# Normalized activations taken straight out of PSUM, column by column, at three norms

## The chip, the cores and the metric

The kernel runs on one core of one Trainium2 chip. The metric is the time of one execution on the device in microseconds (us). Before the change the median of three runs is 930.62 us (930.31 to 931.87).

## The reference

Two transformer blocks over 256 tokens of width 1024 run one after the other: two layers of attention and a gated feed-forward network, then a mixer, a second feed-forward network and an output gate. The part that the change touches is this, three times (norm 1 before the first feed-forward network, norm 2 before the second attention, norm 3 before the second feed-forward network):

```
x = x + g * rms_norm(y, norm_g)
h = rms_norm(x, norm_g) * (1.0 + scale) + shift
... h @ w_in   (or h @ w_qkv)
```

## The kernel before, in words

Each engine has its own program, written out in order, and semaphores tie them together. Every fp32 product is made from fp32r matmuls on an upper part (`hi`, the value rounded) and a lower part (`lo`, value minus `hi`): hi*hi, hi*lo and lo*hi. ScalarE (ACT) writes the upper parts, VectorE (DVE) the lower ones, for the weights (`front_half`, `back_half`, L1317 and L1325; `front`, `back`, L1853 and L1860) as for the activations. Weights come in slabs of 128x2048, four slabs in a ring.

The tokens are two tiles (t = 0, 1) of 128, the 1024 columns two units (c = 0, 1, called s in the matmuls) of four blocks k of 128. So there are four parts: unit 0 (t 0, c 0), 1 (t 0, c 1), 2 (t 1, c 0) and 3 (t 1, c 1).

At a norm (`post_norm`, one on ACT, one on DVE) the work of a tile is: squares of y (`y_square`, L1345), y times its gain row (`y_gain`, L1964), update of x (`x_update`, L1975), squares of x (`x_square`, L1363), the root (`x_root`) and its reciprocal (L1984), x times it (L1987). TensorE (PE) then turns the tile into PSUM (`turn_scaled`, L902). For each unit, gain and shift are applied to the turned blocks: DVE takes blocks 0 and 1 (L1995), ACT blocks 2 and 3 (L1380), both into `yg` in SBUF; ACT copies the unit rounded to `h_hi` (L1390, inside `modulated`); DVE subtracts and writes `h_lo` (`lo_part`, L2007). At these norms both tiles are turned to the same places in PSUM, two blocks to a bank, so tile 1 can't be turned before tile 0 has been read.

PE multiplies in `first_two`: for each tile and unit eight matmuls with `h_hi` (L800 and L802, 512 columns each) after a wait for the whole unit, then four with `h_lo` (L808). The second tile is turned between the eight and the four of unit 1. Behind `first_two` comes a slab by `col_slab` or, at norm 2, `v_slab` (L738 to L740), for which ACT and DVE split the weights only after their `post_norm`, on ACT behind a load of the next activation table.

At the start, PE turns two small tables (`rowsA` with `c`, L936; `rel_rows`, L938), each behind the loads of its own rows. ACT then makes `c_act`, issues eleven small loads, and squares x; DVE sums the first modulation weights with `c_act` (L1875, L1879).

## Time and profile before

| | us |
|---|---|
| median of the runs | 930.62 |
| the profiled execution's own time | 930.76 |
| its span in the profile | 929.0 |
| PE busy | 900.5 |
| DVE busy | 691.6 |
| ACT busy | 513.0 |

The span runs from the first to the last instruction of the profiled execution; its own time is 1.76 us longer. Start times below count from the start of the span. The busy times show which engine is nearly full over the whole span; they don't show what a stage waits for.

### The profile page before, as it was taken

To read this page: it belongs to the slowest core of one execution; us is meant where nothing else is said; L and a number is where in the kernel's file an instruction comes from. 1 tells how busy PE (TensorE), PEld (TensorE's weight loads), DVE (VectorE), ACT (ScalarE), POOL (GpSimd) and SP (SyncE) were. 2 spreads that over 40 slices of the span, in tenths; PEclk is the share of its full clock that TensorE was granted. 3 is DMA by queue.
4 is the path that set the end of the run, shared out by engine and by line. 5 is a ranking of instruction groups with operands and counts; after the bars stand their busy time and mean duration, and the time that the engine had idled before them with its cause. 6 is when DMAs were issued, how large, how long until landed. Compare 5 with 4: busy or idle time off the path is not lost.

```text
span 929.0 us, 14108 instructions
## 1 busy us (share of the span) xinstructions
PE 900.5 (97%) x5676; PEld 807.2 (87%) x5676; DVE 691.6 (74%) x924; ACT 513.0 (55%) x811; POOL 19.0 (2%) x64
## 2 busy tenths in 40 slices
PE   5999999999999999999999999999999999999996
PEld 3999888999999979998798888898987999999875
DVE  5979987888888778989796655556896855555565
ACT  4556647544444387777864444444893744444464
POOL 3000000000000000000000000000000000000000
PEclk9999999999999999999999999999999999999999
DMA  9999962998897927674398655572444866556511
GB/s 338 365 368 348 362 218 93 385 382 316 288 340 247 322 97 233 224 249 154 128 366 284 190 193 185 181 215 91 137 152 165 273 193 193 191 189 228 184 46 46
DMA packets 130851, 212.74 MB, mean 229 GB/s; under 512 B 7793, under 2 KB 96994, under 8 KB 130786
## 3 DMA queue, kind: packets, MB, share of 16 engines
q1 hardware_dynamic: 128896, 206.46, 65.1%
q0 software_dynamic: 1504, 5.26, 1.8%
q8 instruction: 45, 0.74, 0.3%
q10 hardware_dynamic: 386, 0.12, 0.1%
q14 instruction: 20, 0.16, 0.0%
HBM read 210.75 MB, written 1.06 MB: 228 GB/s over the span
## 4 chain that ended last, share of the span: by engine, by line
PE 78%; DVE 11%; ACT 6%; issue 2%; DMA 2%; ACTq 0%; DVEq 0%
PE ps L738 23%; PE ps L739 23%; PE ps L740 23%; PE ps L800 2%; DVE w_lo L1860 2%; PE ps L802 2%; DVE ada_sum L1897 2%; DVE w_lo L1853 2%; DVE ada_sum L1879 2%; DMA raw<-in_moba_w_qkv 1%; PE ps L808 1%; ACT w_hi L1325 1%; ACT w_hi L1317 1%; ACT yg L1380 1%; PE ps L1020 1%
## 5 line engine op out<-in xcount | busy, mean ns | idle before, releaser
L738 PE MATMUL ps<-h_hi,w_hi 128*128 128x256 f32 x912 | 259.3, 284 | 0.0
L740 PE MATMUL ps<-h_hi,w_lo 128*128 128x256 f32 x912 | 258.1, 283 | 0.0
L739 PE MATMUL ps<-h_lo,w_hi 128*128 128x256 f32 x912 | 258.0, 283 | 0.0
L1317 ACT ACTIVATE w_hi<-raw 128x1024 fp32r<-128x1024 f32 x139 | 146.7, 1055 | 191.1 <-PE ps L740 174.9
L1853 DVE TENSOR_TENSOR w_lo<-raw,w_hi 128x1024 fp32r<-128x1024 f32 x139 | 170.0, 1223 | 110.2 <-ACT w_hi L1317 110.1
L738 PEld LDWEIGHTS ps<-h_hi,w_hi 128*128 128x128 f32 x912 | 174.9, 192 | 1.3 <-DVE w_lo L1867 0.2
L739 PEld LDWEIGHTS ps<-h_lo,w_hi 128*128 128x128 f32 x912 | 174.9, 192 | 1.1
L740 PEld LDWEIGHTS ps<-h_hi,w_lo 128*128 128x128 f32 x912 | 174.9, 192 | 0.0
L1860 DVE TENSOR_TENSOR w_lo<-raw,w_hi 128x1024 fp32r<-128x1024 f32 x139 | 169.4, 1218 | 0.7 <-ACT w_hi L1325 0.5
L1325 ACT ACTIVATE w_hi<-raw 128x1024 fp32r<-128x1024 f32 x139 | 145.6, 1048 | 5.9 <-DMA raw<-in_w_up 2.2
L738 PE MATMUL ps<-w_hi,o_hi 128*128 128x512 f32 x264 | 105.1, 398 | 1.5 <-DVE w_lo L1860 1.1
L739 PE MATMUL ps<-w_lo,o_hi 128*128 128x512 f32 x264 | 103.7, 393 | 0.0
L740 PE MATMUL ps<-w_hi,o_lo 128*128 128x512 f32 x264 | 103.6, 393 | 0.0
L738 PE MATMUL ps<-w_hi,h_hi 128*128 128x256 f32 (+1 forms) x280 | 94.5, 337 | 0.9 <-issue 0.9
L740 PE MATMUL ps<-w_hi,h_lo 128*128 128x256 f32 (+1 forms) x280 | 93.6, 334 | 0.0
L739 PE MATMUL ps<-w_lo,h_hi 128*128 128x256 f32 (+1 forms) x280 | 93.6, 334 | 0.0
L1897 DVE SCALAR_TENSOR_TENSOR ada_sum<-ada_raw,c_act,ada_sum 128x1024 f32<-128x1024 f32 x56 | 71.8, 1282 | 1.1
L738 PEld LDWEIGHTS ps<-w_hi,o_hi 128*128 128x128 f32 x264 | 50.1, 190 | 12.1 <-DVE w_lo L1860 1.5
L740 PEld LDWEIGHTS ps<-w_hi,o_lo 128*128 128x128 f32 x264 | 50.0, 189 | 10.7
L738 PEld LDWEIGHTS ps<-w_hi,h_hi 128*128 128x128 f32 x280 | 53.1, 190 | 6.7 <-issue 1.1
L739 PEld LDWEIGHTS ps<-w_lo,o_hi 128*128 128x128 f32 x264 | 50.0, 189 | 9.4
L739 PEld LDWEIGHTS ps<-w_lo,h_hi 128*128 128x128 f32 x280 | 53.1, 190 | 5.4
(340 smaller groups left out, 1240.5 us busy)
## 6 DMA issues: line engine op xcount, KB each, us to landing
ada_raw<-in_ada_w SPq DMA_DIRECT2D x32, 1024.0 KB, 8.7
raw<-in_ffn_w_in SPq DMA_DIRECT2D x52, 512.0 KB, 5.8
raw<-in_ffn_w_out SPq DMA_DIRECT2D x44, 512.0 KB, 6.2
raw<-in_ffn_w_in SPq DMA_DIRECT2D x72, 256.0 KB, 4.0
raw<-in_w_up SPq DMA_DIRECT2D x32, 512.0 KB, 4.6
raw<-in_w_down SPq DMA_DIRECT2D x32, 512.0 KB, 4.5
raw<-in_moba_w_qkv SPq DMA_DIRECT2D x24, 512.0 KB, 10.0
raw<-in_diff_w_qkv SPq DMA_DIRECT2D x20, 512.0 KB, 4.9
```

The lines of the kernel that those rows point to most:

```text
L738: T.matmul(out_ap, hi_s, hi_m, start=start, stop=False, skip_group_check=True)
L739: T.matmul(out_ap, hi_s, lo_m, start=False, stop=False, skip_group_check=True)
L740: return T.matmul(out_ap, lo_s, hi_m, start=False, stop=stop, skip_group_check=True)
L800: T.matmul(ps[:, banks[t]], h_hi[:, 4 * s + k, tokens(t)], wh[:, k], start=s == 0 and k == 0, stop=False, skip_group_check=True)
L802: T.matmul(ps[:, banks[t]], h_hi[:, 4 * s + k, tokens(t)], wl[:, k], start=False, stop=False, skip_group_check=True)
L808: last = T.matmul(ps[:, banks[t]], h_lo[:, 4 * s + k, tokens(t)], wh[:, k], start=False, stop=s == 1 and k == 3, skip_group_check=True)
L1317: A.activation(w_hi[:, n.place, FRONT], raw[:, n.raw_place, FRONT], ACT.Copy).then_inc(front_hi, 1)
L1325: A.activation(w_hi[:, n.place, BACK], raw[:, n.raw_place, BACK], ACT.Copy).then_inc(slab_hi, 1)
L1853: V.tensor_tensor(w_lo[:, n.place, FRONT], raw[:, n.raw_place, FRONT], w_hi[:, n.place, FRONT].bitcast(F32), ALU.subtract).then_inc(front_ ...
L1860: V.tensor_tensor(w_lo[:, n.place, BACK], raw[:, n.raw_place, BACK], w_hi[:, n.place, BACK].bitcast(F32), ALU.subtract).then_inc(slab_lo, 1)
L1879: V.scalar_tensor_tensor(out=ada_sum[:, c, cs], in0=part_place(m)[:, cs], scalar=c_act[:, k:k + 1], in1=ada_sum[:, c, cs], op0=ALU.mult, o ...
L1897: V.scalar_tensor_tensor(out=ada_sum[:, slot], in0=buffer[:, k], scalar=scalar, in1=ada_sum[:, slot], op0=ALU.mult, op1=ALU.add)\
```

## The change

At norms 1 to 3 (`DIRECT`), unit 0 of each tile has a new path. ACT reads its four turned blocks out of PSUM and writes each, with gain and shift, to `h_hi` (`hi_direct`), with a semaphore step after each. PE starts the two products of a block when that block is there. DVE makes the same four blocks for `yg`, in the order 2, 3, 0, 1: blocks 0 and 1 after ACT has read its second block, and ACT reads block 2 after DVE has done 2 and 3 (`t_half`). The DVE order changes: the y gain of tile 1, column half 1, moves ahead of unit 0; the lower part of unit 0 moves ahead of the blocks of unit 1; the lower part of unit 2 moves ahead of the blocks of unit 3. PE turns tile 1 after the lower products of unit 1.

Two pairs of load semaphores become one each, and both waits become one: `rel_rows` counts with `rowsA`, and the two rows for the output gate are waited for together (that part, near the end of the DVE program, and the renamed semaphores are left out below).

```diff
+DIRECT = (1, 2, 3)
+
+
+def begun(z, t, k):
+
+    return 6 * (z - 1) + 3 * t + k + 1
...
             queue.dma_start(rowsA[ROW_SUBLN:ROWS_A, :], diff_subln_g).then_inc(rowsA_loaded, 16)
-            queue.dma_start(rel_rows[:], rel_bias).then_inc(rel_loaded, 16)
+            queue.dma_start(rel_rows[:], rel_bias).then_inc(rowsA_loaded, 16)
...
                 for t in range(ST):
                     for s in range(2):
                         wh, wl = as_halves(w_hi[:, (n + s).place]), as_halves(w_lo[:, (n + s).place])
-                        pe.wait_ge(hi_ready, 4 * z + 2 * t + s + 1)
+                        direct = z in DIRECT and s == 0
+                        if not direct:
+                            pe.wait_ge(hi_ready, 4 * z + 2 * t + s + 1)
                         for k in range(4):
                             if t == 0 and k % 2 == 0:
                                 pe.wait_ge((front_lo, slab_lo)[k // 2], n.plus(s + 1))
+                            if direct and k < 3:
+                                pe.wait_ge(hi_begun, begun(z, t, k))
+                            elif direct:
+                                pe.wait_ge(hi_ready, 4 * z + 2 * t + 1)
                             T.matmul(ps[:, banks[t]], h_hi[:, 4 * s + k, tokens(t)], wh[:, k], start=s == 0 and k == 0,
                                      stop=False, skip_group_check=True)
                             T.matmul(ps[:, banks[t]], h_hi[:, 4 * s + k, tokens(t)], wl[:, k], start=False, stop=False,
                                      skip_group_check=True)
-                        if (t, s) == (0, 1):
+                        if (t, s) == (0, 1) and z not in DIRECT:
                             turn_second()
                         pe.wait_ge(h_ready, 4 * z + 2 * t + s + 1)
                         for k in range(4):
@@ -811,6 +823,8 @@
                             last.then_inc(slab_done, 1)
                     if t == 0:
                         last.then_inc(first_done, 1)
+                        if z in DIRECT:
+                            turn_second()
             def v_slab(n, meanwhile=None):
                 pe.wait_ge(front_lo, n.plus(1))
...
                 last.then_inc(tok_turned, 1)
             pe.wait_ge(ident_step, 2)
-            pe.wait_ge(rowsA_loaded, 48)
+            pe.wait_ge(rowsA_loaded, 64)
             T.transpose(ps[:, 0, 0:ROWS_A], rowsA[0:ROWS_A, :], ident[0:ROWS_A, 0:ROWS_A]).then_inc(tab_turned, 1)
-            pe.wait_ge(rel_loaded, 16)
             T.transpose(ps[0:HEADS, 1, 0:N_BUCKETS], rel_rows[:], ident[0:N_BUCKETS, 0:N_BUCKETS])\
                 .then_inc(rel_turned, 1)
...
                 unit = 2 * t + c
                 t_modulated(z, unit, t, c, gains, shift)
-                act.wait_ge(t_act_ready, 4 * z - 2 + unit + 1)
+                act.wait_ge(t_act_ready, 2 * z + t + 1)
                 act.wait_ge(t_ready, T_BASE[z] + unit + 1)
                 A.activation(h_part(h_hi, t, c), turned_tile(t, c), ACT.Copy).then_inc(hi_ready, 1)
+
+            def hi_direct(z, t, gains, shift):
+
+                act.wait_ge(turned, 4 * z + 2 * t + 1)
+                for k in range(4):
+                    if k == 2:
+                        act.wait_ge(t_half, 2 * (z - 1) + t + 1)
+                    A.activation(h_hi[:, k, tokens(t)], turned_to(z, t, k), ACT.Identity, bias=mods[:, shift, k:k + 1],
+                                 scale=gains[:, k:k + 1]).then_inc(hi_begun if k < 3 else hi_ready, 1)
             def first_copy(pair):
...
                 y_square(b, a, banks, slab, 1, 0)
                 y_square(b, a, banks, slab, 1, 1)
                 act.wait_ge(gain_ready, gains_done)
-                modulated(z, 0, 0, gains, shift)
+                hi_direct(z, 0, gains, shift)
                 y_root(b, 1)
                 modulated(z, 0, 1, gains, shift)
                 x_squares(z, 1)
-                modulated(z, 1, 0, gains, shift)
+                hi_direct(z, 1, gains, shift)
                 modulated(z, 1, 1, gains, shift)
             def tokens_out(n, banks, t):
...
             def t_modulated(z, unit, t, c, gains, shift):
                 dve.wait_ge(turned, 4 * z + unit + 1)
+                if c == 0:
+                    for k in range(2, 4):
+                        last = V.tensor_scalar(turned_tile(t, 0)[:, k], turned_to(z, t, k), gains[:, k:k + 1],
+                                               mods[:, shift, k:k + 1], ALU.mult, ALU.add)
+                    last.then_inc(t_half, 1)
+                    dve.wait_ge(hi_begun, begun(z, t, 1))
                 for f in range(2):
                     k = 4 * c + f
                     last = V.tensor_scalar(turned_tile(t, c)[:, f], turned_to(z, t, k), gains[:, k:k + 1],
...
             def lo_part(z, unit, t, c):
                 dve.wait_ge(hi_ready, 4 * z + unit + 1)
+                if z in DIRECT and c == 0:
+                    dve.wait_ge(t_half, 2 * (z - 1) + t + 1)
+                    dve.wait_ge(t_ready, T_BASE[z] + unit + 1)
                 V.tensor_tensor(h_part(h_lo, t, c), turned_tile(t, c), h_part(h_hi, t, c).bitcast(F32),
                                 ALU.subtract).then_inc(h_ready, 1)
...
                 x_inverse(z, 0)
                 y_variance(b, 1)
                 y_gain(b, banks, 1, 0)
+                y_gain(b, banks, 1, 1)
                 dve.wait_ge(gain_ready, gains_done)
                 turned_part(0)
+                low_part(0)
                 turned_part(1)
-                y_gain(b, banks, 1, 1)
-                low_part(0)
                 y_inverse(b, 1)
                 x_update(b, 1)
                 low_part(1)
                 x_inverse(z, 1)
                 turned_part(2)
+                low_part(2)
                 turned_part(3)
-                low_part(2)
                 low_part(3)
             def bank(n):
```

## Rows read from the trace of the kernel before

**Rows 1.** Page: busy time, share of the span, instructions.
```profile
PE 900.5 (97%) x5676; PEld 807.2 (87%) x5676; DVE 691.6 (74%) x924; ACT 513.0 (55%) x811; POOL 19.0 (2%) x64
```

**Rows 2.** Timeline of PE, norm 1: start, length in us, instruction, idle before.
```profile
140.28 1.04 PE L902 MATMUL ps<-ident,yg 128*128 128x128 f32 x8
142.58 0.50 PE L800 MATMUL ps<-w_hi,h_hi 128*128 128x512 f32 x1 [1.26 <-ACT h_hi L1390]
...
144.54 1.07 PE L808 MATMUL ps<-w_hi,h_lo 128*128 128x512 f32 x4
145.45 0.39 PE L800 MATMUL ps<-w_hi,h_hi 128*128 128x512 f32 x1
...
147.27 1.03 PE L902 MATMUL ps<-ident,yg 128*128 128x128 f32 x8
...
155.02 0.28 PE L738 MATMUL ps<-h_hi,w_hi 128*128 128x256 f32 x1
```

**Rows 3.** Timeline of ACT, norm 1.
```profile
140.98 0.19 ACT L1345 ACTIVATION_READ_ACCUMULATOR hid<-ps 128x1 f32 x1
141.07 0.80 ACT L1380 ACTIVATE yg<-ps,mods,gain 128x128 f32<-128x128 f32 x2
...
145.12 0.63 ACT L1363 ACTIVATE hid<-xt 128x512 f32<-128x512 f32 x1
...
150.10 0.63 ACT L1390 ACTIVATE h_hi<-yg 128x512 fp32r<-128x512 f32 x1
...
152.04 1.06 ACT L1317 ACTIVATE w_hi<-raw 128x1024 fp32r<-128x1024 f32 x1
```

**Rows 4.** Timeline of DVE, norm 1.
```profile
141.00 1.37 DVE L1995 TENSOR_SCALAR yg<-ps,gain,mods 128x128 f32<-128x128 f32 x4 [0.41 <-PE ps L902]
142.28 0.68 DVE L1964 TENSOR_TENSOR yg<-ps,grow 128x512 f32<-128x512 f32 x1
142.88 0.68 DVE L2007 TENSOR_TENSOR h_lo<-yg,h_hi 128x512 fp32r<-128x512 f32 x1
...
143.67 1.42 DVE L1975 SCALAR_TENSOR_TENSOR xt<-yg,rsy,xt 128x512 f32<-128x512 f32 x2
...
146.46 0.88 DVE L1987 TENSOR_SCALAR yg<-xt,rsx 128x512 f32<-128x512 f32 x2
147.91 1.37 DVE L1995 TENSOR_SCALAR yg<-ps,gain,mods 128x128 f32<-128x128 f32 x4 [0.56 <-PE ps L902]
...
153.14 1.23 DVE L1853 TENSOR_TENSOR w_lo<-raw,w_hi 128x1024 fp32r<-128x1024 f32 x1 [1.68 <-ACT w_hi L1317]
```

**Rows 5.** Lines L1380 and L1995 alone: shortest, median, longest in ns.
```profile
L1380 ACT ACTIVATE yg<-ps,mods,gain x24: 440/448/457, 141.1 to 460.4; 128x128 f32<-128x128 f32 x24
...
L1995 DVE TENSOR_SCALAR yg<-ps,gain,mods x24: 398/402/411, 141.0 to 459.7; 128x128 f32<-128x128 f32 x24
```

**Rows 6.** Timeline of PE, norm 2, behind first_two.
```profile
351.18 0.33 PE L930 MATMUL ps<-ident,silu_g 128*128 128x128 f32 x1 [0.58 <-ACT hid L1452]
```

**Rows 7.** Norm 3, timelines of DVE and PE behind first_two.
```profile
463.94 1.23 DVE L1853 TENSOR_TENSOR w_lo<-raw,w_hi 128x1024 fp32r<-128x1024 f32 x1 [1.68 <-ACT w_hi L1317]
...
465.82 0.28 PE L738 MATMUL ps<-h_hi,w_hi 128*128 128x256 f32 x1
```

**Rows 8.** Timeline of PE, the start.
```profile
6.02 0.41 PE L936 MATMUL ps<-ident,hid 105*128 105x105 f32 x1 [6.02 <-DMA hid<-in_diff_subln_g]
7.49 0.21 PE L938 MATMUL ps<-ident,rel_rows 32*8 32x32 f32 x1 [1.07 <-DMA rel_rows<-in_rel_bias]
```

**Rows 9.** Chain of waits in order of time: start, length, what.
```profile
47.11 13.27 DMA raw<-in_moba_w_qkv
```

**Rows 10.** Stretches: us, busy of PE, PEld, DVE, ACT, POOL, granted clock, DMA share, GB/s.
```profile
46.00:48.00 2.00, 2.00 (x19) 2.00 (x19) 2.00 (x2) 1.71 (x2) 0.00 (x0) 1.00 0.97 270
...
134.00:136.00 2.00, 2.00 (x7) 1.56 (x6) 1.37 (x6) 1.55 (x5) 0.00 (x0) 0.53 0.94 356
...
140.00:142.00 2.00, 1.32 (x10) 0.95 (x9) 1.59 (x5) 1.49 (x5) 0.00 (x0) 1.00 0.00 0
```

More of the change, by code:

```diff
@@ L415, in build @@
         gate_rows_loaded, row_step, row_ready = sem("gate_rows_loaded"), sem("row_step"), sem("row_ready")
-        final_row_loaded, brow_loaded = sem("final_row_loaded"), sem("brow_loaded")
+        final_rows_loaded, t_half = sem("final_rows_loaded"), sem("t_half")
         ident_step, const_ready, diag_zero = sem("ident_step"), sem("const_ready"), sem("diag_zero")
@@ L460, in build @@
         out_gained = sem("out_gained")
-        lru_in, inv_ready, rel_loaded, late_loaded = (
-            sem(n) for n in ("lru_in", "inv_ready", "rel_loaded", "late_loaded"))
+        lru_in, inv_ready, hi_begun, late_loaded = (
+            sem(n) for n in ("lru_in", "inv_ready", "hi_begun", "late_loaded"))
         lam_loaded, mod_step = sem("lam_loaded"), sem("mod_step")
@@ L663, in _ @@
             sp.wait_ge(mix_ready, 2)
-            sp.dma_start(grow[:], on_all(norm_final_g_2, 0)).then_inc(final_row_loaded, 16)
-            sp.dma_start(brow, on_all(b_ple_gate_2, 0)).then_inc(brow_loaded, 16)
+            sp.dma_start(grow[:], on_all(norm_final_g_2, 0)).then_inc(final_rows_loaded, 16)
+            sp.dma_start(brow, on_all(b_ple_gate_2, 0)).then_inc(final_rows_loaded, 16)
             load(Slab(MLP + 2 * UP_CHUNKS - 1), rows(w_down_2[0], UP_CHUNKS - 1), as_rows)
@@ L2604, in _ @@
             dve.wait_ge(x_rstd, 11)
-            dve.wait_ge(brow_loaded, 16)
-            dve.wait_ge(final_row_loaded, 16)
+            dve.wait_ge(final_rows_loaded, 32)
             def gate_in(j):
```

## The prediction, before the result was known

> **What bounds the kernel now.** The page's busy times come first: PE is busy for 97% of the span [rows 1], so a change gains only where PE stands still, and every microsecond that PE is made to wait is added to the end. The timeline of PE at a norm comes next [rows 2]. It shows one long gap, 1.26 us ahead of the first product of tile 0 (142.58), released by ACT's rounded copy. The other gaps of `first_two` are small: twelve products of a unit take 2.73 us, unit 1 begins at 145.45 and has its lower products done at 148.2 but for the turning of tile 1 (147.27) between them, and the slab behind `first_two` starts at 155.02. Counting 2.73 us back from there, unit 3 starts at 152.29. Then the timelines of ACT and DVE over the same 15 us [rows 3, 4], since what they have left to do when PE is served decides the next wait. The last work on them is not the norm: ACT's first piece of the next slab starts at 152.04, DVE's at 153.14 and ends at 154.37, and PE uses it at 155.02. That cover is 0.65 us; norm 3 has the same (463.94 + 1.23 = 465.17 against 465.82) [rows 7]. At norm 2 PE waits already, 0.58 us at 351.18 for ACT [rows 6].
>
> **Prices.** A semaphore from one engine is seen by the next some 0.04 to 0.05 us after the end of the instruction (ACT's copy ends at 142.53, PE starts at 142.58). DVE's 128x128 block lasts 0.40 us [rows 5]; four take 1.37 [rows 4], so they start 0.32 apart. ACT's lasts 0.45 [rows 5], two take 0.80 [rows 3]: 0.35 apart, and I use 0.34. A y gain lasts 0.68 and the next DVE instruction starts 0.60 after it (142.28, 142.88); `h_lo` also 0.68. The first matmul after a wait costs about 0.11 more (0.50 against 0.39), otherwise a 512-column product takes 0.228 (eight from 145.45 to 147.27) and four lower ones 0.91 (144.54 to 145.45) [rows 2]. That ACT's block has the same price with `h_hi` as its output no row shows. Its bounds are 0.34 a block (as into `yg`) and 0.63 (the 512-wide copy [rows 3]); I take 0.34, the same read of the same 128 columns. At 0.63 ACT's four blocks of a tile would take up to 4 x 0.29 = 1.2 us longer, at each norm.
>
> **Tile 0 (norm 1; turned blocks readable at 141.00).** DVE now first does the second y gain. It waits for ACT's last sum of squares (140.98 + 0.19 = 141.17) and runs from 141.21; the next starts at 141.81. Blocks 2 and 3: 141.81, 142.13, done 142.53. Blocks 0 and 1: 142.45, 142.77, done 143.17. ACT: blocks 0 and 1 at 141.07 and 141.41 (done 141.52, 141.87), block 2 only when DVE is through 2 and 3: 142.57, block 3 142.91, done 143.36. PE: block 0 at 141.57, 1.01 us earlier than 142.58; block 1 is over at 142.6; block 2 waits to 143.07; block 3 is over at 144.1; the lower part (DVE 143.40 to 144.09) is just there, and unit 0 ends at 145.05 instead of 145.45. Then unit 1: DVE starts its blocks behind that lower part, at 144.00 and 144.32, done 144.72; ACT's blocks 6 and 7 have long been ready, its copy runs 144.76 to 145.39; PE starts unit 1 at 145.44. It started it at 145.45. So the whole head start of tile 0 is spent waiting in front of unit 1: gain 0.
>
> **Tile 1.** DVE's update of x comes behind unit 1's blocks: 144.83 instead of 143.67 [rows 4], and ACT's second sum of squares starts when its second half is done, 146.29 instead of 145.12. From that square to DVE's scaling it is 1.34 us (145.12 to 146.46), so the scaled halves are ready at 148.11 and 148.51 instead of 146.94 and 147.34. PE has unit 1's upper products done at 147.37 and its lower ones at 148.28, then turns tile 1 at 148.28, 1.01 later than at 147.27. From the turning to the first read it is 0.64 us (147.27 to 147.91): 148.92. ACT blocks 0, 1: 148.92, 149.26; DVE 2, 3: 148.92, 149.24, done 149.64; ACT 2, 3: 149.68, 150.02, done 150.47. DVE waits for ACT's block 1 (149.71), then 0 and 1: 149.75, 150.07; lower part of unit 2: 150.51 to 151.20; blocks of unit 3: 151.11, 151.43, done 151.83. ACT's copy of unit 3 starts at 151.87; before, it started at 150.10. **It is 1.77 us later.** PE: unit 2 from 149.42 to 152.28 with short waits, unit 3 from 152.55 with all twelve products done at 155.4, against 155.02: 0.37 late.
>
> **Behind the norm.** All of ACT's and DVE's next work moves by the 1.77 us: ACT loads its table, splits the slab (152.04 becomes 153.81), DVE's lower part starts at 154.91, ends at 156.14, and PE waits to 156.19. Loss of norm 1: 156.19 - 155.02 = 1.17 us. Of these 0.37 is unit 3 and 0.80 the new wait for weights. Norm 3, with the same cover, the same 1.17. At norm 2 PE at 351.18 waits for an ACT instruction behind the same row of work, so all 1.77 us show. After each I add 0.05 for the restart of the array. Sum: 1.17 + 1.77 + 1.17 + 0.15 = 4.26 us. Nothing behind takes it back: PE is the engine without slack [rows 1], so a delay stays. The weights' loads start 1.77 us later too; four slabs in the ring hide that, and without them it would be at most the same 1.77 us once more.
>
> **The start.** The first table's turning (6.02) now waits for `rel_rows` too, which PE sees at 7.49: 1.47 us [rows 8]. Behind it queue `c_act`, ACT's eleven load issues and its squares, and DVE's sums. What hides it is the DMA queue: the load issued at 47.11 lands 13.27 us later [rows 9] and the engines are at a share of 0.97 in the stretch of the issue [rows 10], so a load issued 1.5 us later stands in a queue that never ran dry. Bounds 0 and 1.47; I take 0, nearest to that row. The added semaphore steps and the merged wait near the end: 0, the two rows are asked for long before they are used.
>
> 930.76 + 4.26 = 935.0 for an execution like the profiled one; the median lay 0.14 below it: **934.9 us**.
>
> **Clock.** At 140 to 142 us PE stood still for 1.26 us and the granted clock stayed at 1.00, while at 134 to 136 it was 0.53, behind a row of narrow fp32 matmuls [rows 10]. The change makes several gaps under 1 us out of one of 1.26, so by the row nothing falls. The Trainium skill's "TensorE: Matmul & The Clock Gate", Part 1 (what's actually happening), says that the array's clock is halved after it has been idle and that activity releases it. By that rule too a short gap is harmless, but more of them in a row speak against this change; if it fell, the sum would be that of rival 4.
>
> **The rivals.**
> 1. *Faster: the head start is kept.* If DVE's part fits into the time that PE now spends on unit 0, PE runs on from 141.57 without a gap, each norm gives 1.01 us, and the tail is as covered as before: 930.6 - 3 x 1.01 = 927.6 us. For it: PE needs unit 1 only 2.84 us after its first product, at 144.4, and ACT's side of unit 1 is ready at 144.2. Against it: DVE's program is in order, the second y gain can't start before 141.21, and unit 1's blocks not before 144.00. The point from which it decides is unit 1's copy done by 144.4, 1.0 us earlier than I have it. 0.09.
> 2. *No change: the tail is covered.* If the weights are ready when `first_two` ends (ACT late by less than 1.0 us), only the 0.37 remains at norms 1 and 3, and less than 1.0 at norm 2: 930.6 + 1.7 = 932.3 or less. For it: PE itself is late, which widens the cover to 1.02. Against: 1.77. 0.14.
> 3. *Worse: the start shows.* As forecast, with 1.47 us of the start on the path: 936.4. For it: DVE's chain leads up to the issue at 47.11. Against: the deep queue. 0.10.
> 4. *Worse: the clock falls* to its lower level (1.2 GHz) at the norms, as at 134 us: a product then takes some 0.2 us more, over a stretch like that one (some 8 products) 1.6 us, three times: 939.7. 0.04.
> The forecast itself: 0.63.
>
> **Range.** 931.6 to 937.2: below, rival 2 and part of its way to the forecast; above, rival 3 with a slower ACT block at one norm. Outside lie rival 1, rival 4 and the rest of slower blocks. A measurement can tell 0.2%, 1.86 us, from nothing: faster 0.09, same 0.14, slower 0.77.
>
> **What would show it.** Right: L800's first product about 0.6 us after the first read of the turned blocks instead of 1.6, but unit 1's first product still 5.1 to 5.2 us behind the turning's start; tile 1 turned 8.0 us behind tile 0 instead of 7.0; a wait of PE for L1853 of 0.7 to 0.9 us in front of L738 at norms 1 and 3, and one of about 1.1 us in front of L930 at norm 2. Wrong: unit 1 of tile 0 begins earlier than 5.0 us behind the turning, or L738 waits for nothing, or ACT's `hi_direct` blocks stand more than 0.4 us apart.

## The result, and the profile after

| | before | after |
|---|---|---|
| median of six runs each | 930.62 us (929.73 to 931.98) | 937.30 us (935.57 to 939.20) |
| profiled execution, its span | 930.76, 929.0 | 935.57, 933.7 |

The ratio is 1.0075, with a 95% interval of 1.0063 to 1.0087: the change costs 6.7 us, where 4.3 were forecast. The profiled execution of after is the fastest of its six, so the pair of profiles shows only 4.7. One execution in all that follows, of the kernel e9, took 1452.51 us at a mean granted clock of 0.576, where the kernel's eleven others took 930.83 to 934.58; it is left out of every comparison.

Where they lie is read from five fixed points of PE's timeline: the narrow matmuls with `ones` that close the stage of the start, the first turning of each norm (T), and the first product of the slab behind `first_two`.

| stretch | before | after | difference |
|---|---|---|---|
| start to `ones` | 129.61 | 130.77 | +1.16 |
| `ones` to T1 | 10.67 | 9.07 | -1.60 |
| norm 1, T to slab | 14.74 | 16.19 | +1.45 |
| norm 2, T to attention's turning | 16.86 | 18.92 | +2.06 |
| norm 3, T to slab | 14.74 | 16.19 | +1.45 |
| all other stretches | | | +0.18 |

Of the +0.18, 0.08 lie behind norm 3, where the merged wait for the rows of the output gate is; 0.11 lie between norms 1 and 2. So the merged wait costs next to nothing, and the ring of slabs hides the later loads, both as forecast.

The -1.60 is the clock and no part of the change. Stretches of before and after (us; busy time of PE, PEld, DVE, ACT, POOL; granted clock, share of the DMA engines, GB/s); the stretch from 134 to 136 of before stands in [rows 10]:

```profile
136.00:138.00 2.00, 2.00 (x7) 1.53 (x6) 1.05 (x3) 0.13 (x1) 0.00 (x0) 0.62 0.29 119
```
```profile
134.00:136.00 2.00, 2.00 (x12) 1.68 (x12) 1.96 (x5) 0.49 (x1) 0.00 (x0) 1.00 1.08 390
136.00:138.00 2.00, 2.00 (x10) 1.67 (x9) 1.17 (x8) 1.19 (x5) 0.00 (x0) 1.00 0.76 307
```

Before's profiled execution had the clock at its lower level (1.2 GHz) for much of the 4 us behind the narrow matmuls (0.53 and 0.62 of full speed granted in two stretches), after's had not (1.00). In the traces of the other kernels below, this stretch lasts 9.1, 10.7 or 12.3 us, also where the code up to there is before's word for word (9.08 in e7). That is of the size by which runs of one kernel spread (2.3 and 3.6 us in the table above); that it is the cause of the spread isn't shown, though slower executions have the lower mean clock (after: 0.999 in the fastest, 0.994 in the two slowest). In the profiled pair it hides 1.6 of the 6.3 us that the other rows add up to.

PE at norm 1 of after, start and length (against [rows 2]):

```profile
139.84 1.04 PE L916 MATMUL ps<-ident,yg 128*128 128x128 f32 x8
141.23 0.47 PE L812 MATMUL ps<-w_hi,h_hi 128*128 128x512 f32 x1 [0.34 <-ACT h_hi L1411]
...
142.73 0.47 PE L812 MATMUL ps<-w_hi,h_hi 128*128 128x512 f32 x1 [0.35 <-ACT h_hi L1411]
...
145.08 0.50 PE L812 MATMUL ps<-w_hi,h_hi 128*128 128x512 f32 x1 [0.17 <-ACT h_hi L1403]
...
147.03 1.07 PE L820 MATMUL ps<-w_hi,h_lo 128*128 128x512 f32 x4
147.94 1.04 PE L916 MATMUL ps<-ident,yg 128*128 128x128 f32 x8
...
156.03 0.39 PE L744 MATMUL ps<-h_hi,w_hi 128*128 128x256 f32 x1 [0.58 <-DVE w_lo L1875]
```

The one gap of 1.26 us has become short ones. The first product comes 1.39 behind the turning instead of 2.30; unit 1 comes 5.24 behind it instead of 5.17. So the head start is gone before unit 1. Tile 1 is turned at +8.10 (6.99), the slab starts at +16.19 (14.74), and now it waits for weights. DVE (against [rows 4]) and ACT (against [rows 3]) show why:

```profile
140.76 0.69 DVE L1986 TENSOR_TENSOR yg<-ps,grow 128x512 f32<-128x512 f32 x1 [0.61 <-ACT hid L1358]
141.37 0.72 DVE L2017 TENSOR_SCALAR yg<-ps,gain,mods 128x128 f32<-128x128 f32 x2
142.01 0.72 DVE L2023 TENSOR_SCALAR yg<-ps,gain,mods 128x128 f32<-128x128 f32 x2
142.97 0.69 DVE L2038 TENSOR_TENSOR h_lo<-yg,h_hi 128x512 fp32r<-128x512 f32 x1 [0.24 <-ACT h_hi L1411]
143.58 0.72 DVE L2023 TENSOR_SCALAR yg<-ps,gain,mods 128x128 f32<-128x128 f32 x2
...
144.41 1.42 DVE L1997 SCALAR_TENSOR_TENSOR xt<-yg,rsy,xt 128x512 f32<-128x512 f32 x2
...
147.20 0.88 DVE L2009 TENSOR_SCALAR yg<-xt,rsx 128x512 f32<-128x512 f32 x2
...
150.28 0.69 DVE L2038 TENSOR_TENSOR h_lo<-yg,h_hi 128x512 fp32r<-128x512 f32 x1
...
154.74 1.23 DVE L1875 TENSOR_TENSOR w_lo<-raw,w_hi 128x1024 fp32r<-128x1024 f32 x1 [1.68 <-ACT w_hi L1330]
```
```profile
142.13 0.81 ACT L1411 ACTIVATE h_hi<-ps,mods,gain 128x128 fp32r<-128x128 f32 x2 [0.70 <-DVE yg L2017]
144.39 0.63 ACT L1403 ACTIVATE h_hi<-yg 128x512 fp32r<-128x512 f32 x1 [0.58 <-DVE yg L2023]
...
148.57 1.57 ACT L1411 ACTIVATE h_hi<-ps,mods,gain 128x128 fp32r<-128x128 f32 x4 [1.61 <-PE ps L916]
...
151.71 0.63 ACT L1403 ACTIVATE h_hi<-yg 128x512 fp32r<-128x512 f32 x1 [0.86 <-DVE yg L2023]
...
153.65 1.06 ACT L1330 ACTIVATE w_hi<-raw 128x1024 fp32r<-128x1024 f32 x1
```

DVE's update of x starts 4.57 behind the turning (144.41 - 139.84), before it was 3.39. Three things in a row make up 1.16 of the 1.18: six blocks stand ahead of it instead of four (a pair is followed 0.64 later by the next instruction), 0.64; the lower part waits for ACT from 142.65 (142.01 + 0.64) to 142.97, 0.32; the second y gain, now first, has to wait for ACT's sum and starts at +0.92, where the blocks started at +0.72, 0.20. This is how the time adds up in this trace; e3 below shows that the 0.20 doesn't come back when the gain is moved, since other waits take its place. ACT's last copy is at +11.87 (9.82), its split of the next slab at +13.81 (11.76).

At norm 2 (against [rows 6]) and norm 3 (against [rows 7]) PE waits for the same late work:

```profile
351.82 0.39 PE L744 MATMUL ps<-w_hi,h_hi 128*128 128x256 f32 x1 [0.79 <-DVE w_lo L1875]
...
354.36 0.33 PE L944 MATMUL ps<-ident,silu_g 128*128 128x128 f32 x1 [0.84 <-ACT hid L1474]
...
470.44 0.39 PE L744 MATMUL ps<-h_hi,w_hi 128*128 128x256 f32 x1 [0.61 <-DVE w_lo L1875]
```

At norm 2 the slab behind `first_two` also waits for its weights (0.79 us, it starts at +16.38; before it started at +14.69 without a wait), and attention's turning then waits once more for ACT.

The start: PE's first line (against [rows 8]), the chain's transfer (against [rows 9]), stretches ahead of its issue, and the issues of loads on the queue of SyncE (SP) in the same time, each first before, then after:

```profile
7.83 0.41 PE L950 MATMUL ps<-ident,hid 105*128 105x105 f32 x1 [7.83 <-DMA rel_rows<-in_rel_bias]
```
```profile
48.79 12.73 DMA raw<-in_moba_w_qkv
```
```profile
42.00:44.00 2.00, 2.00 (x18) 2.00 (x18) 1.60 (x6) 1.27 (x3) 0.00 (x0) 1.00 1.10 370
44.00:46.00 2.00, 2.00 (x19) 2.00 (x18) 1.98 (x4) 2.00 (x4) 0.00 (x0) 1.00 1.06 390
```
```profile
42.00:44.00 2.00, 2.00 (x18) 2.00 (x19) 1.67 (x3) 0.00 (x0) 0.73 (x1) 1.00 0.78 212
44.00:46.00 2.00, 2.00 (x19) 2.00 (x18) 1.89 (x6) 1.58 (x4) 0.00 (x0) 1.00 0.90 305
...
48.00:50.00 2.00, 2.00 (x19) 2.00 (x18) 2.00 (x3) 1.65 (x3) 0.00 (x0) 1.00 0.94 243
```
```profile
43.00:44.00 1.00, 1.00 (x10) 1.00 (x10) 1.00 (x3) 1.00 (x3) 0.00 (x0) 1.00 1.07 379
```
```profile
43.00:44.00 1.00, 1.00 (x10) 1.00 (x10) 0.67 (x2) 0.00 (x0) 0.53 (x1) 1.00 0.54 102
```
```profile
31.75 5.04 SPq L589 DMA_DIRECT2D raw<-in_moba_w_qkv  x2
40.84 0.37 SPq L539 DMA_DIRECT2D ada_raw<-in_ada_w  x1
```
```profile
32.38 4.44 SPq L595 DMA_DIRECT2D raw<-in_moba_w_qkv  x2
42.53 0.37 SPq L545 DMA_DIRECT2D ada_raw<-in_ada_w  x1
```

PE's first turning is 1.81 us late, the load at the end of the start's chain is issued 1.68 late and lands 1.14 late (61.54 against 60.38). From 42 to 46 the mean is (212 + 305) / 2 = 259 GB/s instead of 380: the queue did run thin. Some 486 KB less were moved in these 4 us, which at 380 GB/s is an estimated 1.3 us, near the 1.14. The hole follows a pause between two issues: before, SP issued nothing from 36.79 (31.75 + 5.04) to 40.84, 4.05 us, and the loads already queued bridged it (379 GB/s at 43 to 44). After, the pause is 5.71 us (36.82 to 42.53), since the issue that ends it is as late as the rest of the chain, and the rate falls to 102 GB/s.

### The profile page after: what moved, and what is told of

It is laid out like the page before. It is cut to its first block, busy times and chain, and to the rows that moved or that the text cites. A ratio compares the mean times of both kernels' runs of the same rounds, so it can differ in the third digit from the quotient of the medians.

```text
span 933.7 us, 14127 instructions
## 1 busy us (share of the span) xinstructions
PE 903.0 (97%) x5675; PEld 805.1 (86%) x5676; DVE 695.9 (75%) x936; ACT 513.7 (55%) x817; POOL 17.8 (2%) x64
## 4 chain that ended last, share of the span: by engine, by line
PE 76%; DVE 13%; ACT 6%; issue 3%; DMA 2%; ACTq 0%; DVEq 0%
PE ps L744 23%; PE ps L746 22%; PE ps L745 22%; DVE w_lo L1875 2%; DVE w_lo L1882 2%; DVE ada_sum L1919 2%; DVE ada_sum L1901 2%; DMA raw<-in_moba_w_qkv 1%; PE ps L812 1%; PE ps L814 1%; PE ps L820 1%; ACT w_hi L1330 1%; ACT w_hi L1338 1%; DVE yg L2023 1%; DMA rel_rows<-in_rel_bias 1%
## 5 line engine op out<-in xcount | busy, mean ns | idle before, releaser
L744 PEld LDWEIGHTS ps<-w_hi,o_hi 128*128 128x128 f32 x264 | 49.7, 188 | 12.3 <-DVE w_lo L1882 1.5
L746 PEld LDWEIGHTS ps<-w_hi,o_lo 128*128 128x128 f32 x264 | 49.6, 188 | 10.7
L746 PEld LDWEIGHTS ps<-w_hi,h_lo 128*128 128x128 f32 x280 | 53.1, 190 | 5.3
```

What stands on the lines that cost most here:

```text
L744: T.matmul(out_ap, hi_s, hi_m, start=start, stop=False, skip_group_check=True)
L746: return T.matmul(out_ap, lo_s, hi_m, start=False, stop=stop, skip_group_check=True)
```

## The experiments

Each was timed in 5 to 12 executions (after in 6), beside 17 to 29 of the kernel before, whose median was then 930.2 to 930.4 (after beside six, 930.62). From e2 on, but for e7 and e8, the kernels are the changed one with `rel_rows` waited for apart again. The table gives, for the profiled execution, the `ones` point, then for norm 1 the turning of tile 1 and the slab behind T1, the same for norm 3's slab, and attention's turning behind T2.

| kernel | median us | ratio, 95% interval | `ones` | turn 2 | slab 1, 3 | norm 2 |
|---|---|---|---|---|---|---|
| before | 930.62 | | 129.61 | +6.99 | +14.74, 14.74 | +16.86 |
| after | 937.30 | 1.0075 [1.0063, 1.0087] | 130.77 | +8.10 | +16.19, 16.19 | +18.92 |
| e1 start only | 932.01 | 1.0020 [1.0010, 1.0029] | 130.55 | +6.95 | +14.70, 14.74 | +16.86 |
| e2 norms only | 935.57 | 1.0056 [1.0043, 1.0070] | 129.09 | +8.10 | +16.19, 16.18 | +18.92 |
| e3 gain behind | 934.57 | 1.0050 [1.0037, 1.0063] | 128.96 | +7.86 | +16.00, 15.99 | +18.73 |
| e4 split ahead | 933.24 | 1.0035 [1.0023, 1.0047] | 129.14 | +8.09 | +15.40, 15.43 | +17.96 |
| e5 turn between | 935.21 | 1.0053 [1.0040, 1.0066] | 129.81 | +7.89 | +16.04, 16.04 | +18.78 |
| e6 all three | 931.92 | 1.0021 [1.0011, 1.0031] | 129.83 | +7.86 | +15.21, 15.24 | +17.78 |
| e7 before, split ahead | 929.30 | 0.9989 [0.9979, 0.9998] | 129.14 | +6.99 | +14.71, 14.71 | +16.18 |
| e8 `rel_rows` first | 930.95 | 1.0011 [0.9999, 1.0023] | 130.42 | +7.00 | +14.72, 14.69 | +16.89 |
| e10 tile 0 only | 933.70 | 1.0029 [1.0017, 1.0042] | 128.72 | +8.08 | +15.81, 15.84 | +17.97 |
| e13 tile 1 only | 932.52 | 1.0022 [1.0010, 1.0034] | 129.20 | +6.99 | +15.07, 15.08 | +17.81 |
| e11 tile 1, split ahead | 929.30 | 0.9980 [0.9969, 0.9991] | 129.52 | +6.99 | +14.30, 14.30 | +16.87 |
| e12 the same, not at norm 2 | 928.89 | 0.9987 [0.9975, 0.9999] | 129.14 | +6.95 | +14.28, 14.27 | +16.18 |

**e1, the start alone.** On the kernel before:

```diff
-            queue.dma_start(rel_rows[:], rel_bias).then_inc(rel_loaded, 16)
+            queue.dma_start(rel_rows[:], rel_bias).then_inc(rowsA_loaded, 16)
-            pe.wait_ge(rowsA_loaded, 48)
+            pe.wait_ge(rowsA_loaded, 64)
-            pe.wait_ge(rel_loaded, 16)
```

> The kernel before, with one edit of the change alone: rel_rows counts with rowsA and PE waits for all four loads before its first turning. Theory A (the DMA queue runs thin between 40 and 48 us, so loads issued later land later): PE's first turning at 7.5 to 7.9 us instead of 6.02, the narrow matmuls with ones ahead of the output projection's second tile start at 130.6 to 130.9 instead of 129.61, and the time is 1.1 to 1.7 us above before: 931.8 to 932.3. Rival B (the queue hides it, as forecast): they start at 129.6 and the time is 930.6.

PE's first line, and the same hole in the stretches; the norms are as before:

```profile
7.73 0.41 PE L936 MATMUL ps<-ident,hid 105*128 105x105 f32 x1 [7.73 <-DMA rel_rows<-in_rel_bias]
```
```profile
42.00:44.00 2.00, 2.00 (x19) 2.00 (x19) 1.66 (x4) 0.00 (x0) 0.72 (x1) 1.00 0.87 216
44.00:46.00 2.00, 2.00 (x19) 2.00 (x19) 1.89 (x6) 1.67 (x4) 0.00 (x0) 1.00 0.90 316
```

The start costs time by itself. How much is read best over all traces: in eleven kernels with the loads apart (before included) PE begins at 5.73 to 6.52 and `ones` stands at 128.72 to 129.83, median 129.14; in the three merged ones (after, e1, e8) it begins at 7.53 to 7.83 and `ones` stands at 130.42 to 130.77. That is 1.4 us, most of PE's delay at the start (median 7.73 against 6.06, 1.67). Theory A fits: PE at 7.73, `ones` at 130.55, the median 932.01; B is out. The hole goes with the late issue in every trace: in the eleven SP takes up issuing again at 40.47 to 41.25 and 365 to 377 GB/s are moved at 42 to 44, in the three it does at 42.23 to 42.53 and 212 to 237 GB/s are moved. The profiled before, at 129.61, is one of the late ones of its eleven, which is why the pair shows only 1.16.

**e2, the norms alone**: the opposite edit, on the changed kernel.

> The changed kernel with the start as before: rel_rows has a count of its own again (it shares that of the lambda load, which is used 300 us later, because no semaphore is free). Theory A: the time falls from 937.3 by 1.1 to 1.7 us, to 935.6 to 936.2; the three norms keep their cost of 1.45, 2.06 and 1.45 us from the first turning to the slab behind first_two (L930's turning at norm 2), as in the profile of after. Rival B: 937.3, nothing falls. Rival C (the medians differ by a lower clock that the new gaps bring): granted clock lower than before's in most runs, 0.994 to 0.996 against 0.997 and more, and more than 5.5 us above before.

Turning and slabs are those of after to 0.01 us. The two parts add up: ratios 1.0020 and 1.0056 against 1.0075. Against rival C, at like clocks the cost of the norms is the same: e2's two executions at a mean granted clock of 0.999 took 933.78 and 933.93, the three of before beside them at 0.998 took 928.71 to 929.48, some 4.8 us less. Four of e2's six do have the 0.994 to 0.996 that C named, so that it has no share at all isn't shown.

**e3, the second y gain back behind unit 1's blocks.**

```diff
-                y_gain(b, banks, 1, 1)
                 dve.wait_ge(gain_ready, gains_done)
                 turned_part(0)
                 low_part(0)
                 turned_part(1)
+                y_gain(b, banks, 1, 1)
```

> As e2_norms_only, with the second y gain of tile 1 put back behind the blocks of unit 1 on DVE. Theory A (what decides is the sum of DVE's instructions ahead of the update of x, in whatever order): unit 1 of tile 0 starts 4.6 us behind the turning instead of 5.24, but tile 1 is turned at 7.9 instead of 8.10, so each norm gives back only 0.2 us, 0.6 us in all, 0.06%. Rival D (the y gain ahead of unit 0 is what costs): each norm gives back 0.6 us or more, 1.8 to 2 us in all.

The turning comes at +7.86 and unit 1 starts at +4.59, both as theory A had it: 0.2 us per norm. The medians of e2 and e3 are too near to tell them apart. But it is not the 0.20 by which the gain had to wait for ACT's sum. DVE's update and its scaling of x in e3:

```profile
145.72 1.42 DVE L1998 SCALAR_TENSOR_TENSOR xt<-yg,rsy,xt 128x512 f32<-128x512 f32 x2
...
148.51 0.88 DVE L2010 TENSOR_SCALAR yg<-xt,rsx 128x512 f32<-128x512 f32 x2
```

T1 is at 141.20 here, so the update starts at +4.52, only 0.05 earlier than in after (+4.57), and the scaling at +7.31 (+7.36). PE turns tile 1 0.55 behind the start of the scaling in e3 and e6 and 0.54 in e5, but 0.74 behind it in after, where it is still busy with unit 1's lower products. So what e3 gives back is PE's lateness and not DVE's; e5 gives back the same by another edit.

**e4, the next slab's front half split ahead of tile 1 on ACT** (`front_half`), only `back_half` behind the table load.

```diff
                 x_squares(z, 1)
+                front_half(ahead)
                 hi_direct(z, 1, gains, shift)
...
-                split_hi(n + 2)
+                back_half(n + 2)
```

> As e2_norms_only, with ACT splitting the front half of the slab behind first_two before it reads tile 1, where it stands idle for 1.6 us, instead of behind the table load. Theory A (about half of each norm's cost is the wait for these weights): no wait of PE in front of that slab at norms 1 and 3, which starts 15.45 to 15.55 us behind the turning instead of 16.19; at norm 2 the turning of queries and keys starts 0.95 us earlier; in all 2.3 us less than e2_norms_only, which leaves 2.5 to 3 us above before. Rival E (it is unit 3 that is late, the weights follow): less than 0.7 us in all.

The slab starts without a wait, 0.79 us earlier at norm 1 and 0.75 at norm 3, and attention's turning at norm 2 comes 0.96 earlier; the median is 2.3 under e2's. That is theory A, and E is out. So at norms 1 and 3 half of the loss was the weights' lateness; the other 0.66 to 0.69 are PE's own products, which come late with tile 1. The early split fits into ACT's idle time ahead of tile 1 (1.61 us in the rows above).

**e5, the turning of tile 1 back between unit 1's upper and lower products**.

```diff
-                        if (t, s) == (0, 1) and z not in DIRECT:
+                        if (t, s) == (0, 1):
                             turn_second()
...
-                        if z in DIRECT:
-                            turn_second()
```

> The norms of the change, with the loads of the start kept apart, and with the second tile's turning put back between the upper and the lower products of the first tile's second unit. The kernel that has the change's norms turns the second tile 8.10 us behind the first turning (6.99 before the change). Theory A (VectorE's update of x is late by itself: its two blocks taken out of PSUM and the waits around them lie ahead of x's update, and the scaled x is there only 7.6 to 7.7 us behind the turning, so the place of the turning on TensorE costs only the last 0.3 to 0.4): turning at +7.65 to +7.8, the slab behind the norm at +15.8 to +15.9, some 0.3 to 0.4 us per norm less, median 1 us under 935.6. Rival B (the place of the turning on TensorE is the cost): turning back at +7.0 to +7.1, the slab at +15.1, 1.1 us per norm less, median 3.3 us less, 932.3.

PE turns tile 1 at +7.89, after a wait for DVE:

```profile
146.78 1.09 PE L914 MATMUL ps<-ident,yg 128*128 128x128 f32 x8 [0.54 <-DVE yg L2008]
```

So the place of the turning costs 0.2 us of the 1.1, and DVE's late update of x the rest; at the slab 0.15 of it is left (+16.04). Theory A had put it at 0.3 to 0.45; rival B is out.

**e6, e3, e4 and e5 together.**

> All three repairs at once on the change's norms, the loads of the start apart: the gain of y's last half behind the second unit's blocks, the next slab's front half split ahead of the second tile's blocks on ScalarE, and the second tile turned between the second unit's upper and lower products. Theory A (the costs lie in series: 0.2 + 0.8 + 0.35 per norm come off together): turning at +7.4 to +7.5, slab at +14.7 to +14.8, attention's turned tokens at norm 2 at +17.0 to +17.2; the three norms within 0.3 us of the kernel before in all, median 930.2 to 931.0. Rival B (the repairs overlap, only the largest counts): slab at +15.2 or later, median 932.5 or more.

The slab at +15.21 is what rival B said (15.2 or later), and A's 14.7 to 14.8 is out; yet it is 0.19 earlier than with the largest repair alone (e4, 15.40), and the median, 931.92, lies between A (up to 931.0) and B (932.5 or more). The turning is at +7.86, as in e3 and e5 alone: these two repairs give the same 0.2 us, not 0.2 each. The line shows PE waiting 1.12 us for x while DVE's update still starts at +4.52 (145.00 - 140.48), since the gain is in front of it wherever it stands:

```profile
148.34 1.09 PE L914 MATMUL ps<-ident,yg 128*128 128x128 f32 x8 [1.12 <-DVE yg L2010]
```

**e7, e4's split alone, on the kernel before.**

> The kernel before, with one edit: at the three norms ScalarE splits the front half of the next slab of weights ahead of the second tile's first unit, and only the back half behind its table load. Theory A (before the change the products of the norm are the bound at norms 1 and 3, and the weights are ready in time, so that the edit is worth nothing there; at norm 2, where the tokens' turning waits for ScalarE's copy behind the split, up to 0.5 us): slab at +14.7 at norms 1 and 3, median 929.7 to 930.4. Rival B (the half-split's 0.6 to 0.9 us ahead of the second tile delays its copy to the upper part): slab at +15.0 or more, median 931 or more. Rival C (the wait for weights was on the path before, too): slab at +14.3 or less, median 929 or less.

Slabs as before, and attention's turning 0.68 us earlier (A said up to 0.5): the first version that beats the kernel before, by 0.11%, with an interval that ends just short of nothing (0.02% to 0.21%). The points of the trace add up to 0.7 us, the medians differ by 0.9.

**e8, e1 with the load of `rel_rows` issued first of the four.**

> The kernel before with the merged start (both turnings of the table rows wait for all four small loads), but with the small table's load issued first of the four in place of last. With it last, TensorE began at 7.73 (6.02 before), and everything up to the norm's first narrow products came 0.9 to 1.2 us later, median ratio 1.002. Theory A (the delay of TensorE's first turning is handed through: ScalarE's, VectorE's and the next weight loads' issues are late by the same): TensorE begins at 6.6 to 7.1, the narrow products are 0.3 to 0.8 us late in place of 0.9 to 1.2, ratio 1.0005 to 1.0015. Rival B (not the landing but the joint wait costs): TensorE begins at 6.6 to 7.1 and the time stays at ratio 1.002.

Theory A's premise failed: PE begins at 7.53, not by 7.1, and now the load that is late is that of `diff_subln_g`, which is now the fourth in order: what is late is the last of the four, whichever it is. `ones` at 130.42 fits the line of the start's traces, but with a delay so near e1's this run can't tell the two theories apart.

```profile
7.53 0.41 PE L936 MATMUL ps<-ident,hid 105*128 105x105 f32 x1 [7.53 <-DMA hid<-in_diff_subln_g]
```

**e10, the direct path in tile 0 only, and e13, in tile 1 only.** The same condition stands on ACT and DVE; the other tile goes as before the change, and in e13 so does the place of the turning.

```diff
-                        direct = z in DIRECT and s == 0
+                        direct = z in DIRECT and s == 0 and t in TILES
```

> The direct path for the first token tile alone, with the changed kernel's place of the turning; the second tile goes as before the change; the loads of the start apart. Theory A (the first tile's direct path carries the whole delay of the turning): turning at +8.1, then the second tile's 7.75 of before: slab at +15.8 to +15.9, median 934 to 935. Rival B (the two tiles' costs are bound to each other): slab at +16.2, median 935.6, or at +14.7 to +15.1.

> The direct path for the second token tile alone: the first tile goes as before the change (VectorE's order of the kernel before in it, the turning of the second tile between upper and lower products), the loads of the start apart. Theory A (the late turning of the second tile comes from the first tile's direct path alone, by VectorE's two more blocks ahead of x's update): turning at +6.99 again; behind it the tile takes 8.0 to 8.1 to the next slab as in the changed kernel, since ScalarE's split comes as late (7.75 before): slab at +15.0 to +15.1, median 930.9 to 931.8. Rival B (the second tile's direct path costs nothing of its own): slab at +14.7, median 930.2.

This first run of the kernel, e9, had a median of 932.23 in its eleven usable executions, ratio 1.0017 [1.0005, 1.0030]. Its profiled execution was the one of 1452.51 us, so the rows of tile 1 come from the same kernel once more, e13:

> The direct path for the second tile alone, loads of the start apart, once more for its trace: its time was 1.0017 of before. Theory A: turning at +6.99, slab at +15.0 to +15.1 (the second tile's own cost 0.3, by weights that are split too late), median 931 to 932.5. Rival B: slab at +14.7, and the 1.0017 comes from somewhere behind the norms.

The halves are separate and add up. Tile 0's path gives the late turning and nothing else (slab +15.81: 1.07 us). Tile 1's path leaves the turning at +6.99 and costs 0.33, by the weights:

```profile
148.46 1.03 PE L924 MATMUL ps<-ident,yg 128*128 128x128 f32 x8
...
156.54 0.39 PE L754 MATMUL ps<-h_hi,w_hi 128*128 128x256 f32 x1 [0.62 <-DVE w_lo L1884]
```

1.07 + 0.33 = 1.40, of 1.45. At norm 2 the same sum is 1.11 + 0.95 = 2.06, all of it, and here tile 1's path costs nearly as much as tile 0's. The medians fit roughly: e10's is just under its range (934 to 935), e13's at the upper end of its own.

**e11, tile 1 only, with e4's split.**

> The direct path for the second tile alone, and ScalarE splits the front half of the next slab ahead of that tile. Theory A (with the weights ready the direct path takes 7.35 from the turning to the slab, as in the kernel with all three repairs, 7.72 without it): turning at +6.99, slab at +14.3 to +14.4 at norms 1 and 3, 0.4 us per norm less than before, and attention's turned tokens at norm 2 at +15.8 to +16.2: span 925 to 926 without a clock loss, median 928.2 to 928.9, below the 929.3 of the early split alone. Rival B (ScalarE's half-split now runs into the second tile's turning, since that comes at +6.99 and not +7.86): the first block is late by up to 0.5, slab at +14.7 or more, median 929.3 or more.

Rival B is out at norm 1: PE waits for nothing behind the turning, and the slab starts 7.31 behind it (156.11 - 148.80) instead of 7.75:

```profile
148.80 1.04 PE L924 MATMUL ps<-ident,yg 128*128 128x128 f32 x8
...
156.11 0.28 PE L754 MATMUL ps<-h_hi,w_hi 128*128 128x256 f32 x1
```

So by the points of the trace the idea of the change is worth 0.44 us at norms 1 and 3, in the tile behind which nothing else waits. At norm 2 it costs 0.69: attention's turning is at +16.87, not the 15.8 to 16.2 expected, where the early split alone has +16.18 (e7). The time doesn't show the gain: the median, 929.30, is e7's, above the 928.2 to 928.9 of theory A, and the two ratios' intervals overlap.

**e12, the same but with norm 2 in the order of before** (`DIRECT = (1, 3)`).

> As the kernel with the direct path in the second tile alone and the early split, but with the direct path at norms 1 and 3 only; norm 2 keeps the order of before with the early split. Theory A (at norm 2 the direct path makes ScalarE late, which the products do not see but attention's turned tokens do: +16.87 with it, +16.18 without it): slab at +14.3 at norms 1 and 3, attention's turning at +16.2 at norm 2; 0.6 to 0.7 us less than with the direct path at all three, median 928.4 to 928.9, some 1.6 us under the kernel before. Rival B (the late turning at norm 2 is no part of the path, what follows it takes the 0.7 back): median 929.3 as with all three.

0.46 at norm 1, 0.68 at norm 2, 0.47 at norm 3: 1.6 us less than before by the points, 1.37 by the medians (928.89 against 930.26). Its ratio's interval overlaps e11's and e7's, so that norm 2 is better off without the direct path (+16.18 against +16.87), and that tile 1's direct path gains at norms 1 and 3 over the early split alone (+14.28 against +14.71), is shown by the points, not by the time.

## Why the prediction was wrong, and where it was right

The forecast was 934.9 us in a range of 931.6 to 937.2; the measured 937.3 lies above both. Slower was right, and so was the mechanism at the norms. The step that failed is the start, put at 0 because the DMA queue would hide it; it cost 1.4 us of the 2.4 by which the sum fell short, and 0.7 are the norms, mis-sized. By its own steps:

- **Tile 0, gain 0.** Right. Unit 1's first product 5.24 behind the turning (5.16 worked out), update of x at +4.57 (4.55), turning of tile 1 at +8.10 (8.00).
- **ACT's block as into `yg`.** Right: the line L1411 lasts 448 to 459 ns, median 455, against 448 in [rows 5].
- **Tile 1, mis-sized.** ACT's last copy was to be 1.77 us late (at +11.59) and is 2.05 (at +11.87). 0.10 of the 0.28 is the turning. The rest gathers in waits that follow one another: DVE's blocks 0 and 1 start at +9.58 instead of +9.47, its lower part at +10.44 instead of +10.23, ACT's copy 0.82 behind the next blocks' start instead of 0.76. I had priced the hand-overs between ACT and DVE at 0.04 to 0.05 each from one pair of rows; an instruction that has its data late by a hair, behind two or three waits, came about 0.1 us later than that (DVE's lower part 0.13 behind the end of its blocks). Why, no run shows. PE's unit 3 is late by the same 0.28: it starts at +12.55 instead of +12.27.
- **Behind the norm.** The form was right: all of the lateness reaches the weights' split, less the cover of before. Norms 1 and 3 cost 1.17 + 0.28 = 1.45, norm 2 costs 1.77 + 0.28 = 2.05; measured 1.45, 2.06, 1.45. Of the 1.45, e4 puts 0.79 down to the weights (0.80 worked out) and leaves 0.66 for PE's products (0.37 worked out): the 0.28 is there. The 0.15 for restarts of the array, which no row had shown, wasn't there. The norms' sum is 4.96, where 4.26 was forecast. Two of the signs named beforehand missed: PE's waits for weights last 0.58 and 0.61 in the profile (0.7 to 0.9 said), and the wait for ACT at norm 2 lasts 0.84 (1.1 said), because the slab ahead of it waits 0.79 for weights, which the prediction hadn't seen.
- **The start, costed at nothing: the step that failed.** The argument was that the load issued at 47.11 takes 13.27 us, so the queue is deep and "never ran dry". But that latency tells how deep the queue is once the ring's loads are in it, not whether it stayed full on the way there. It had 4.05 us without an issue to bridge before, and did; the late chain made them 5.71, and it didn't (102 GB/s at 43 to 44). The thin stretch that [rows 10] does show, 270 GB/s at 46 to 48, isn't where the time went: it comes back as 243 at 48 to 50. The latency fell from 13.27 to 12.73: the queue gave back a third of the 1.68 and passed on the rest. It costs 1.16 in the profiled pair and 1.4 over all traces, by which the upper bound of 1.47, and rival 3, were the better value. The chain of waits pointed there as well: from 6.02 on it runs through ACT's load issues, its squares and DVE's sums to that load.
- **Clock.** No fall at the norms: the granted clock is 1.00 in every stretch from 140 to 156, 336 to 356 and 455 to 473 of after, with waits of 0.2 to 0.8 us on PE. The Trainium skill's "TensorE: Matmul & The Clock Gate", Part 1 (what's actually happening), ties the lower clock to idleness of the array. Here the fall comes behind the narrow matmuls, with PE busy for 2.00 of 2.00 us in the profile's sense, and in some executions only.
- **Range.** Rival 3 stood at 0.10, and the upper end left room for it and a little more, for the norms too only by 0.2: 934.9 + 1.4 + 0.7 = 937.0. 4.96 + 1.4 = 6.4 of the 6.7 measured; the last 0.3, which carry the time over the end, stay open (single runs of one kernel spread by more).

## What to carry to other kernels

Starting an engine earlier gains only if the next thing that it waits for also comes earlier: here the work was moved to DVE, ahead of the update that releases the next tile, and the same edit in the last tile, where nothing but the next weights stands behind it, gained 0.44 us at two of the three norms by the trace, once these were split ahead. When waits are merged or an early load is made to wait, follow the chain of waits from there, and ask of the pauses between issues, which the delay lengthens, whether the loads already queued still bridge them; the latency of one transfer doesn't tell. Here pauses of up to 4.05 us were bridged (the eleven traces) and those of 5.40 and more were not (e8, e1, after); where between them the limit lies, no run shows. Before adding work to an engine that has an idle stretch elsewhere, try to move work into that stretch: e7 did nothing but that, and came out 0.11% ahead of the kernel before.

## What the hardware showed that was not expected

- The clock's fall behind the narrow matmuls is not the kernel's alone: of like kernels, some executions show it and some not, and when it comes the 9.1 us from `ones` to T1 become 10.7 or 12.3. In the profiled executions of 12.3 (e3, e4, e11, e13) the granted clock is 0.50 from 134 to 138, in those of 9.1 it is 1.00.
- Four small loads are issued one after the other on ACT's queue within 1.7 us (0.75 to 2.45 in before), and the fourth is there 1.5 to 2.0 us after the first three. In the eleven kernels that wait for it apart, PE starts on the first three at 5.73 to 6.52 and on the fourth, of 1 KB, at 7.48 to 8.39; where all four are waited for together, PE starts at 7.53 to 7.83, whether the fourth is `rel_rows` (after, e1) or `diff_subln_g` (e8). Why the fourth is so late, no run here shows.
